# Memory keys computed between the loads and a reordered first mixer without a barrier, together with values beside ones as stationary operand and a mask matmul in the second mixer

## The chip, the cores and the metric

The kernel runs on all 8 NeuronCores of one Trainium2 chip. Each core does the same program on its own eighth of the data and exchanges nothing with the others. The metric is the device time of the slowest core in microseconds (us). Differences of less than about 0.5% cannot be told from no change here.

## What is computed

One inference step of a two-layer decoder with width 1024. A core has one prompt of 2048 tokens and 16 short samples of 8 new tokens each (128 tokens), each sample with 2048 cached tokens of its own.

```python
# every layer l
z = rmsnorm(h, g_mix[l]) @ w_in[l];  z_tok, z_mem = z[..., :512], z[..., 512:]
tok = pool_mix(...)        if l == 0    # trailing means over 2, 4, 8, 16 tokens, one 128x128 map per group
tok = fox_attention(...)   if l == 1    # causal, 8 heads of 64, logit += f_q - f_k
mo = mem_attention(rmsnorm(z_mem), mem_k[l], mem_v[l])   # 4 heads of 128 over 256 memory rows
h = h + concat(tok, mo) @ w_out[l]
h = h + swiglu(rmsnorm(h, g_ffn[l]), w_gu[l], w_down[l])
# after layer 0: keys, values and log-forget values once, for fox_attention of layer 1
```

For the prompt, the memory keys and values are computed from `mem_prompt` (256 rows: norm, a 1024x1024 projection for each layer, a norm of the keys) and are outputs too. For each sample they are read from HBM (`cmk`, `cmv`), as are its 16 pages of keys and values (`ck`, `cv`, found through a page table) and of log-forget values (`clf`).

## The kernel before

Everything is transposed: the stream `hT` is 5 tiles, channels on partitions, four prompt tiles of 512 tokens (0 to 3) and tile 4 with the 128 sample tokens. `TILE_ORDER` is (4, 0, 1, 2, 3). Each engine has its program written out by hand as a function (`pe`, `act`, `dve`, `pool`, `sp`), and all run in order; semaphores tie them. The stages are:

1. **Loads.** `sp` loads 17 blocks of x, then 2 of the memory prompt, 512 KB each, through three staging buffers `stg`; PE transposes each (L684). `pool` queues the two memory projections `wmkv` at the start.
2. **Memory keys and values.** For each layer and each half of the 256 rows (4 units): 16 matmuls (L696), a key norm that goes ACT, DVE, ACT, DVE, ACT, and 4 transposes (L704). Then `fence` (L405): every engine waits until all are done, since the first mixer's weights and buffers take the same room. Only then `pool` loads `w0in` and `w0out`.
3. **First mixer**, one tile after another: norm, input projection (L443), head norms of the memory queries, window sums on POOL (L1746) and DVE (L1465), the pooling map (L730), memory attention, output projection (L631). For tile 4 the memory attention is `mem_sample` (L485), for the 16 samples in turn: load keys `mks0` and values `mvs0` (one buffer each), transpose the keys (L494), copy them, scores (L505), exp, values (L517), divide.
4. **FFN 0**, then **keys and values** of all 17 blocks of 128 tokens (`project`, `keys`), then the **second mixer** for prompt tiles J = 0 to 3: norm, input projection, attention over 4J+4 key chunks for each of 8 heads, memory attention (`mem_prompt`), output projection; then **FFN 1**.

In the attention of tile J, `scores` makes a bank [128 keys, 512 queries] with one matmul whose contraction is 64 rows (L840), ACT takes the exponential to `PT` (L1188), POOL multiplies the 128x128 corner of a diagonal chunk with a triangle (`mask`, L1801), and PE multiplies with `PT` as stationary operand and 65 columns of `Vp` (64 values and a column of ones) as moving one: four matmuls (L860). Two banks (`LONG`) collect heads in turn. The result has tokens on partitions; DVE divides (L1609, L1613) to `otok`, and PE transposes it back (L880) behind the last head.

The samples' work of layer 1 is a stream of 144 steps (16 samples, each 8 steps of two pages and one of memory), driven by `slot()` on every engine. Slots stand between the other work: 2 for each block of the keys-and-values stage, 4 in each input projection, 4 in each `mem_prompt`, and one after every fourth block of the attention (8, 16, 24, 32 for J = 0 to 3). In slot s, PE does the values of step s-2 (L552, L555), transposes the keys of step s (L584) and does the scores of step s-1 (L598); DVE copies the keys (L1313) and adds the bias to `tmpS` (L1337); ACT takes the exponential to `Ps` (L1016); POOL gathers with

```python
load_values(s + 1)      # into Vr[n % 3], after the values of step n - 3
load_keys(s + 3)        # into Kr[n % 3], after the transposes of step n - 3
```

Of the kernel before, what the change touches and what calls it, by code (L numbers as in the profile page):

```python
# [6 lines left out]
F32 = mybir.dt.float32  # L7
# [6 lines left out]
D = 1024  # L14
# [130 lines left out]
def build_program(nphys=NPHYS, known=None):  # L145
# [64 lines left out]
    masks_b = sb("masks_b", [128, 128], BF16)  # L210
# [37 lines left out]
    a = [R0]  # L248
# [35 lines left out]
    Vp = [sb("Vp%d" % i, [128, 4, 8, 65], BF16, a) for i in range(4)]  # L284
    lfgs = [sb("lfg%d" % i, [128, 16, 8], F32, a) for i in range(2)]
    Ps = [sb("Ps%d" % i, [128, 192], BF16, a) for i in range(2)]
# [10 lines left out]
    otok = sb("otok", [128, 4, 8, 64], BF16, [place["xk"] + 4096])  # L297
# [6 lines left out]
    biasJ = sb("biasJ", [128, 16, 8], F32, a)  # L304

    Kr = [sb("Kr%d" % i, [128, 2, 512], BF16, [place["stg%d" % i] + 2048]) for i in range(3)]
    Xs = sb("Xs", [128, 8, NSAMP], BF16, [place["mkT0"]])
    Vr = [sb("Vr0", [128, 2, 512], BF16, [place["mvb0"]])] + [sb("Vr%d" % i, [128, 2, 512], BF16, a) for i in (1, 2)]
    KTg = [sb("KTg%d" % i, [128, 4, 2, 128], BF16, a) for i in range(2)]
    qbd = sb("qbd", [128, 4, BPC, 16], BF16, a)  # L310
    qTs = sb("qTs", [128, 4, NSAMP], BF16, a)
    qms1 = sb("qms1", [128, 4, NSAMP], BF16, a)
    tmpS = [sb("tmpS%d" % i, [128, 192], F32, a) for i in range(2)]
    biasbs = [sb("biasb%d" % i, [128, 17, 8], F32, a) for i in range(2)]

    CAT = {(0, i): xn[2 + k % 2] for k, i in enumerate(TILE_ORDER)}
# [12 lines left out]
    LOADS = [("x", i, t) for i in range(NT) for t in range(TILES[i][1] // 128)] + [("m", 0), ("m", 1)]  # L329
# [21 lines left out]
    for l in range(2):  # L351
        for mc in range(2):
            stg_use(("mv", l, mc))
            stg_use(("mk", l, mc))
# [30 lines left out]

    def step(n):
        return STEPS[n] if 0 <= n < len(STEPS) else (None, 0, 0)
# [23 lines left out]
    def pe(e):  # L411
        w = Eng(e)
        count = {"slot": 0}
# [46 lines left out]
        def mem_prompt(l, i):  # L460
# [24 lines left out]
        def mem_sample():  # L485
            for b in range(BPC):
                kt = ("mt", b)
                B.take(ALL, kt)
                w.wait_ge(*B.empty(kt))
                w.wait_ge(T.sem("mks"), 16 * (b + 1))  # L490
                for h in range(4):
                    for mc in range(2):
                        o = h * 256 + mc * 128
                        tr = e.transpose(B.tb(kt)[:, o:o + 128], mks0[:, mc, h * 128:(h + 1) * 128], ident_b)  # L494
                tr.then_inc(*B.full(kt))
                ks = ("mss", b)
                bk = B.take(ALL, ks)
                w.wait_ge(*B.empty(ks))
                w.wait_ge(*B.drained(kt))
                for h in range(4):  # L500
                    w.wait_ge(*B.drained(("ip", 0, 4, 4 + h)))
                for mc in range(2):
                    for h in range(4):
                        o = (mc * 4 + h) * 8
                        mm = e.matmul(bk[:, o:o + 8], lhsT=mksT0[:, h, mc * 128:(mc + 1) * 128],  # L505
                                      rhs=qm0[:, h, b * 8:(b + 1) * 8], start=True, stop=True)
                mm.then_inc(*B.full(ks))
                kn = ("mns", b)
                bk = B.take(ALL, kn)
                w.wait_ge(*B.empty(kn))  # L510
# [397 lines left out]
    def act(e):  # L908
# [54 lines left out]
        def mem_prompt(l, i):  # L963
# [13 lines left out]
            for h in range(4):  # L977
# [3 lines left out]
                if l:  # L981
                    slot()
# [1020 lines left out]
```

## Time and profile before

| | |
|---|---|
| median of 3 runs | 2669.36 us (2669.11 to 2681.46) |
| the profiled execution | 2673.76 us |
| its span, slowest core (all: 2648.4 to 2671.5) | 2671.5 us |
| PE busy (share of the span) | 2149.8 us (80%) |
| DVE, ACT, POOL busy | 980.5, 763.6, 457.2 us |
| mean granted TensorE clock | 0.804 |

The span is from the first to the last instruction of a core. "PE busy" counts matmuls from start to a modelled end, at whatever clock TensorE had; the granted clock is 1.00 at 2.4 GHz and 0.50 at 1.2 GHz, so a busy PE can be at half speed. Busy time of an engine counts only where others wait for it.

### The profile page before, as it was taken

To read this page: it belongs to the slowest core of one execution; us is meant where nothing else is said; L and a number is where in the kernel's file an instruction comes from. 1 tells how busy PE (TensorE), PEld (TensorE's weight loads), DVE (VectorE), ACT (ScalarE), POOL (GpSimd) and SP (SyncE) were. 2 spreads that over 40 slices of the span, in tenths; PEclk is the share of its full clock that TensorE was granted. 3 is DMA by queue.
4 is the path that set the end of the run, shared out by engine and by line. 5 is a ranking of instruction groups with operands and counts; after the bars stand their busy time and mean duration, and the time that the engine had idled before them with its cause. 6 is when DMAs were issued, how large, how long until landed. Compare 5 with 4: busy or idle time off the path is not lost.

```text
span 2671.5 us, 43446 instructions; the slowest of 8 cores (2648.4 to 2671.5 us)
## 1 busy us (share of the span) xinstructions
PE 2149.8 (80%) x15144; PEld 1122.7 (42%) x15144; DVE 980.5 (37%) x1945; ACT 763.6 (29%) x1567; POOL 457.2 (17%) x582
## 2 busy tenths in 40 slices
PE   4433666699999998666676787898799899999998
PEld 3122222244444443333334354455355544444445
DVE  1311333354324445444433323223322344433445
ACT  1212433340111011322234343444454441111012
POOL 0012000200000001121224252344244200000000
PEclk9655778799999999666675857656755799999999
DMA  8166000232133105354465364466666342123103
GB/s 216 56 104 87 1 0 1 32 55 37 21 48 48 25 1 89 59 92 90 90 112 81 57 90 72 67 95 97 85 101 97 57 64 32 23 41 48 24 1 135
DMA packets 130346, 168.90 MB, mean 63 GB/s; under 512 B 12140, under 2 KB 73708, under 8 KB 130139
## 3 DMA queue, kind: packets, MB, share of 16 engines
q0 software_dynamic: 115328, 134.39, 35.0%
q1 hardware_dynamic: 14811, 31.74, 3.3%
q8 instruction: 131, 2.15, 0.3%
q14 instruction: 76, 0.62, 0.1%
HBM read 278.90 MB, written 20.51 MB: 112 GB/s over the span
## 4 chain that ended last, share of the span: by engine, by line
PE 66%; issue 10%; ACT 9%; DVE 7%; DMA 5%; POOL 2%; ACTq 0%; DVEq 0%; SPq 0%; POOLq 0%; another core or an unknown queue 0%
PE bank L652 24%; PE bank L668 12%; PE bank L631 4%; PE bank L443 4%; PE bank L778 4%; PE bank L840 3%; PE bank L584 3%; PE bank L860 3%; DMA mks<-cmk 2%; DMA stg<-xp 2%; PE bank L421 2%; ACT PT L1188 2%; PE bank L552 2%; ACT rstd L930 1%; ACT xn L941 1%
## 5 line engine op out<-in xcount | busy, mean ns | idle before, releaser
L652 PE MATMUL bank<-xn,wgu 128*128 128x512 bf16 (+1 forms) x3520 | 654.1, 348 | 2.7 <-DVE xn L1229 2.5
L652 PEld LDWEIGHTS bank<-xn,wgu 128*128 128x128 bf16 x3520 | 316.4, 98 | 337.2 <-issue 6.6
L1282 DVE TENSOR_TENSOR hT<-bank,hT 128x512 f32<-128x512 f32 (+1 forms) x560 | 327.5, 607 | 118.4 <-PE bank L631 60.1
L1039 ACT ACTIVATE sg<-bank 128x512 f32<-128x512 f32 (+1 forms) x220 | 117.0, 533 | 800.5 <-PE bank L652 797.4
L668 PE MATMUL bank<-aT,wdn 128*128 128x512 bf16 (+1 forms) x1760 | 329.4, 348 | 1.2 <-DVE hT L1282 0.8
L1371 DVE TENSOR_TENSOR aT<-bank,sg 128x512 bf16<-128x512 f32 (+1 forms) x220 | 134.0, 611 | 483.9 <-PE bank L652 482.7
L668 PEld LDWEIGHTS bank<-aT,wdn 128*128 128x128 bf16 x1760 | 157.4, 98 | 169.6 <-issue 6.9
L1698 POOL DMA_INDIRECT Vr<-cv,idx x128 | 123.0, 961 | 491.5 <-PE bank L555 238.8
L1188 ACT ACTIVATE PT<-bank,biasJ 128x512 bf16<-128x512 f32 (+1 forms) x320 | 186.8, 617 | 61.2 <-PE bank L840 29.2
L1313 DVE COPY KTg<-bank 128x1024 bf16<-128x1024 bf16 x144 | 99.1, 688 | 264.1 <-PE bank L584 259.4
L840 PE MATMUL bank<-qT,KTp 64*128 64x512 bf16 (+1 forms) x320 | 171.5, 541 | 0.1
L1658 POOL DMA_DIRECT2D wgu<-w_gu x44 | 38.9, 890 | 702.8 <-PE bank L668 455.8
L860 PE MATMUL bank<-Vp,PT 128*128 128x65 bf16 x1088 | 117.0, 241 | 46.1 <-POOL PT L1801 36.1
L552 PE MATMUL bank<-Ps,Vr 128*64 128x8 bf16 x2048 | 76.2, 191 | 81.2 <-ACT Ps L1016 48.5
L1688 POOL DMA_INDIRECT Kr<-ck,idx x128 | 123.3, 963 | 86.2 <-PE bank L584 44.3
L860 PEld LDWEIGHTS bank<-Vp,PT 128*128 128x128 bf16 x1088 | 67.6, 120 | 166.4 <-issue 162.6
L584 PE MATMUL bank<-cb,Kr 128*128 128x128 bf16 x1152 | 132.9, 287 | 0.0
L1016 ACT ACTIVATE Ps<-tmpS 128x128 bf16<-128x128 f32 (+1 forms) x128 | 40.4, 316 | 287.5 <-DVE tmpS L1337 157.9
L552 PEld LDWEIGHTS bank<-Ps,Vr 128*64 128x64 bf16 x2048 | 66.0, 142 | 100.7 <-issue 94.9
L778 PE MATMUL bank<-wkv,xk 128*128 128x512 bf16 x256 | 96.7, 535 | 9.6 <-DVE xk L1229 4.6
L584 PEld LDWEIGHTS bank<-cb,Kr 128*128 128x128 bf16 x1152 | 98.9, 129 | 4.6
L443 PE MATMUL bank<-xn,w0in 128*128 128x512 bf16 (+1 forms) x320 | 78.8, 392 | 16.6 <-DVE xn L1229 15.5
(235 smaller groups left out, 2219.6 us busy)
## 6 DMA issues: line engine op xcount, KB each, us to landing
wgu<-w_gu POOLq DMA_DIRECT2D x44, 512.0 KB, 8.6
wdn<-w_down POOLq DMA_DIRECT2D x10, 1024.0 KB, 14.7
stg<-xp SPq DMA_DIRECT2D x16, 512.0 KB
y_p<-stg SPq DMA_DIRECT2D x16, 512.0 KB
wmkv<-w_mkv POOLq DMA_DIRECT2D x4, 1024.0 KB, 33.5
mks<-cmk POOLq DMA_DIRECT2D x16, 256.0 KB, 4.2
mvs<-cmv POOLq DMA_DIRECT2D x16, 256.0 KB, 4.3
vrp<-stg SPq DMA_DIRECT2D x16, 256.0 KB
```

The lines of the kernel that those rows point to most:

```text
L443: mm = e.matmul(bk[:, 0:n], lhsT=wt[:, kk, c * 128:(c + 1) * 128], rhs=X[:, kk, 0:n], start=kk == 0, stop=kk == 7)
L552: e.matmul(bk[hh * 64:(hh + 1) * 64, c * 8:(c + 1) * 8], lhsT=src, rhs=P[:, o:o + 8], start=j == 0 and r == 0 and h < 2, stop=r == 2, skip ...
L584: tr = e.transpose(B.tb(kt)[:, o:o + 128], Kr[n % 3][:, r, c * 128:(c + 1) * 128], ident_b)
L652: mm = e.matmul(bk[:, 0:n], lhsT=wgu[s][:, kk, half, jj * 128:(jj + 1) * 128], rhs=xn[i][:, kk, :], start=kk == 0, stop=kk == 7)
L668: mm = e.matmul(bk[:, 0:n], lhsT=wd[:, jj, c * 128:(c + 1) * 128], rhs=aT[i][:, jj, :], start=jj == 0, stop=jj == nj - 1)
L778: mm = e.matmul(bk[:, 0:m], lhsT=x[:, kk, cs], rhs=wt[:, kk, :], start=kk == 0, stop=kk == 7)
L840: e.matmul(bk[:, nq0:512], lhsT=KTp[kc // 4][hp, c, (kc % 4) * 128:(kc % 4 + 1) * 128], rhs=qT[hp, c, nq0:512], start=True, stop=True).the ...
L860: mm = e.matmul(acc[:, tq, :], lhsT=PT[PTS[(J, h, kc)]][:, tq * 128:(tq + 1) * 128], rhs=Vp[kc // 4][:, kc % 4, h, :], start=kc == 0 and t ...
L1188: e.activation(out=PT[PTS[(J, h, kc)]][:, nq0:512], in_=B.t(key)[:, nq0:512], func=AF.Exp, scale=0.125, bias=biasJ[:, kc, h:h + 1]).then_i ...
L1282: e.tensor_tensor(out=hT[i][:, c, :], in0=B.t(key)[:, 0:n], in1=hT[i][:, c, :], op=ALU.add).then_inc(*B.drain(key))
L1371: e.tensor_tensor(out=aT[i][:, 2 * jb + jj, :], in0=B.t(key)[:, 0:n], in1=sg[SGS[(l, j, i)]][:, 0:n], op=ALU.mult).then_inc(*B.drain(key))
L1688: e.indirect_dma_start(out=Kr[n % 3][:, :, :].rearrange("p r f -> p (r f)"), out_offset=None, in_=ck, in_offset=bass.IndirectOffsetOnAxis( ...
```

## The change

It touches four places.

**Loads and memory.** The memory prompt's two blocks and tile 4 are loaded first. The four memory units stand between the loads of x, with their results in buffers of their own (`mout`) rather than in the staging buffers. The fence is gone: `w0in` has its own room and is queued at the start, `w0out` once the second memory unit has been projected.

**First mixer.** Tile 4 gets its input projection only. Its 16 samples go through `slot0()`, one slot after each head of `mem_prompt(0, i)` and one after the next tile's norm (19 slots), with two buffers each for keys, transposed keys, values and probabilities. The pooling map of a prompt tile comes after its memory attention, and the norm of the next tile before its output projection. `out_proj(0, 4)` comes last but one.

**Second mixer.** The mask becomes a matmul that adds -1e9 above the diagonal into the scores bank; the POOL multiplication is gone. The value matmul has the values beside ones as stationary operand and `PT` as moving one, one matmul for each block; its bank holds the head's 64 channels on one half of the partitions and the sum of the exponentials on the other. ACT makes 1/sum with a logarithm and an exponential on 64 partitions (`den`), DVE multiplies straight into `X1` (`divide`). `otok` and its transposes are gone. `mem_prompt(1, J)` now comes before the attention.

**Samples of layer 1.** The values beside ones take more room, and the stream gives it up: `KTg`, `Ps`, `tmpS`, `biasb` and `lfg` have one buffer instead of two, `Vr` two instead of three. The values are gathered one slot later. Within a slot, PE does the scores before the transposes, and DVE `tmpS` before the key copy.

```diff
-        for ld in LOADS: ...              # pe: all loads, then the memory units, then
-        fence(e, w, "pe", 0)
+        load(LOADS[0:3])                  # the memory prompt and tile 4
+        norm(("mem",))
+        load(LOADS[3:7])
+        for u in range(4):
+            memory_project(*UNITS[u])
+            if u < 3:
+                load(LOADS[7 + 4 * u:11 + 4 * u])
+            else:
+                norm(("mix", 0, 4))
+            memory_keys(*UNITS[u])
...
-        for i in TILE_ORDER:
-            norm(("mix", 0, i))
-            in_proj(0, i, w0in)
...
+        in_proj(0, 4, w0in)
+        norm(("mix", 0, 0))
+        for i in range(4):
+            in_proj(0, i, w0in)
+            if i == 0:
+                pooled(4)
...
+            mem_scores(0, i, 0)
+            mem_prompt(0, i)              # slot0() after every head
+            pooled(i)
+            if i < 3:
+                norm(("mix", 0, i + 1))
+                slot0()
+            else:
...
+                out_proj(0, 4)
                 norm(("ffn", 0, 4))
                 norm(("ffn", 0, 0))
             out_proj(0, i)
...
+                if diagonal:              # in scores
+                    mm = e.matmul(bk[:, nq0:nq0 + 128], lhsT=ident_b, rhs=later_b[:, :], start=False, stop=True, ...)
+            mem_scores(1, J, 0)
+            mem_prompt(1, J)
...
-                for tq in range(nq0, 4):
-                    mm = e.matmul(acc[:, tq, :], lhsT=PT[PTS[(J, h, kc)]][:, tq * 128:(tq + 1) * 128],
-                                  rhs=Vp[kc // 4][:, kc % 4, h, :], ...)
+                mm = e.matmul(B.t(ka)[:, nq0:512], lhsT=value_weights(kc, h), rhs=PT[PTS[(J, h, kc)]][:, nq0:512],
+                              start=kc == 0, stop=kc == 4 * J + 3, skip_group_check=True)
...
+            def den(h):                   # act, two blocks behind the head's last
+                e.activation(out=rstds[s][lo:lo + 64, :], in_=B.t(ka)[64 - lo:128 - lo, :], func=AF.Ln, scale=1.0)
+                e.activation(out=rstds[s][lo:lo + 64, :], in_=rstds[s][lo:lo + 64, :], func=AF.Exp, scale=-1.0)
...
+            def divide(h):                # dve
+                e.tensor_tensor(out=X1[lo:lo + 64, h // 2, :], in0=B.t(ka)[lo:lo + 64, :], in1=rstds[...][lo:lo + 64, :], ...)
...
-            if kind and n >= 3:           # pool, load_values
-                w.wait_ge(*values_done(n - 3))
+            if kind and n >= 2:
+                w.wait_ge(*values_done(n - 2))
...
-            load_values(s + 1)            # pool, slot
+            load_values(s)
             load_keys(s + 3)
```

How the order of instructions moves, at three places. First PE in the first mixer, before: the end of the samples' loop (L494 transposes, L505 scores, L517 and L521 values), tile 4's output projection, and the next tile's norm and input projection.

```order
L494 MATMUL bank<-cb,mks_107 128x128 x8
L505 MATMUL bank<-qm_102,mksT_108 128x8 x8
L517 MATMUL bank<-Pms_111,mvs_109 128x8 x8
L521 MATMUL bank<-Pms_111,cb 128x32 x2
L631 MATMUL bank<-xn_55,w0out 128x128 x64
L421 MATMUL bank<-xn_56,cb 128x512 x8
L443 MATMUL bank<-xn_56,w0in 128x512 x48
```

PE after the change, from the last head of a prompt tile's memory attention (L485, L490) on: a slot with one sample's values (L517, L520), the transposes of the one two behind it (L532) and the scores of the one between (L544), then the pooling map (L764), the next tile's norm (L436), a slot, and the output projection (L654).

```order
L485 MATMUL bank<-Pm_113,mvb_61 128x512 x2
L490 MATMUL bank<-Pm_113,cb 128x512 x2
L517 MATMUL bank<-Pms_118,mvs_125 128x8 x8
L520 MATMUL bank<-Pms_118,cb 128x32 x2
L532 MATMUL bank<-cb,mks_121 128x128 x8
L544 MATMUL bank<-qms_116,mksT_122 128x8 x8
L764 MATMUL bank<-yT,wpl 128x512 x4
L436 MATMUL bank<-xn_57,cb 128x512 x8
L517 MATMUL bank<-Pms_117,mvs_124 128x8 x8
L520 MATMUL bank<-Pms_117,cb 128x32 x2
L532 MATMUL bank<-cb,mks_119 128x128 x8
L544 MATMUL bank<-qms_116,mksT_123 128x8 x8
L654 MATMUL bank<-xn_56,w0out 128x512 x64
```

The samples' chain of transposes, scores and values for one sample has become three links that stand in different slots, between the prompt's matmuls; the norm has moved ahead of the output projection.

Second, PE in the attention of J = 3, before: two of four blocks (scores L840, values L860 with `PT` stationary), then a slot.

```order
L840 MATMUL bank<-qT,KTp_125 128x512
L860 MATMUL bank<-Vp_128,PT_150 128x65 x4
L840 MATMUL bank<-qT,KTp_125 128x512
L860 MATMUL bank<-Vp_128,PT_151 128x65 x4
L552 MATMUL bank<-Ps_135,Vr_159 64x8 x8
L555 MATMUL bank<-Ps_135,cb 64x32 x2
L552 MATMUL bank<-Ps_135,Vr_159 64x8 x8
L555 MATMUL bank<-Ps_135,cb 64x32 x2
L584 MATMUL bank<-cb,Kr_154 128x128 x8
L598 MATMUL bank<-qbd,KTg_161 128x16 x8
```

The same place after the change (scores L881, values L902 with `PT` moving), the slot and the two blocks behind it; then a diagonal block with its mask matmul (L885).

```order
L881 MATMUL bank<-qT,KTp_139 128x512
L902 MATMUL bank<-PT_159,Vp_142 128x512
L575 MATMUL bank<-Ps,Vr_167 64x8 x8
L578 MATMUL bank<-Ps,cb 64x32 x2
L575 MATMUL bank<-Ps,Vr_167 64x8 x8
L578 MATMUL bank<-Ps,cb 64x32 x2
L610 MATMUL bank<-qbd,KTg 128x16 x8
L630 MATMUL bank<-cb,Kr_164 128x128 x8
L881 MATMUL bank<-qT,KTp_141 128x512
L885 MATMUL bank<-later_b,cb 128x128
L902 MATMUL bank<-PT_158,Vp_144 128x512
```

Four matmuls of 65 columns have become one of 512, `Ps` and `KTg` have lost their numbers, and the transposes stand behind the scores.

Third, POOL in the attention of J = 3, before: the mask multiplications (L1801) between the gathers of the sample stream.

```order
L1801 TENSOR_TENSOR PT_148<-PT_148,cb 128x128
L1801 TENSOR_TENSOR PT_149<-PT_149,cb 128x128
L1698 DMA Vr_158<-cv,idx_86 128x1024
L1688 DMA Kr_156<-ck,idx_86 128x1024
L1801 TENSOR_TENSOR PT_150<-PT_150,cb 128x128
```

After the change only the gathers are left on it.

```order
L1799 DMA Vr_167<-cv,idx_87 128x1024
L1789 DMA Kr_163<-ck,idx_87 128x1024
L1799 DMA Vr_168<-cv,idx_87 128x1024
L1789 DMA Kr_164<-ck,idx_87 128x1024
L1799 DMA Vr_167<-cv,idx_87 128x1024
```

## Rows read from the trace of the kernel before

**Rows 1.** The page's first part: busy us, share of the span, instructions.

```profile
PE 2149.8 (80%) x15144; PEld 1122.7 (42%) x15144; DVE 980.5 (37%) x1945; ACT 763.6 (29%) x1567; POOL 457.2 (17%) x582
```

**Rows 2.** Stretches, loads to FFN 0: length, busy us, clock, DMA share, GB/s.

```profile
0.00:20.00 20.00, 1.99 (x9) 1.65 (x10) 1.25 (x3) 1.87 (x2) 3.32 (x8) 1.00 0.85 188
20.00:73.00 53.00, 30.92 (x146) 25.68 (x146) 12.44 (x18) 11.59 (x22) 0.00 (x0) 0.93 0.83 211
73.00:127.00 54.00, 25.81 (x87) 9.89 (x86) 19.84 (x37) 14.15 (x37) 0.79 (x2) 0.69 0.11 39
127.00:146.00 19.00, 1.02 (x5) 1.05 (x6) 2.41 (x2) 0.60 (x3) 2.92 (x4) 0.50 0.96 158
146.00:173.00 27.00, 13.41 (x101) 10.41 (x99) 9.47 (x34) 7.15 (x23) 5.99 (x8) 0.63 0.56 91
173.00:264.00 91.00, 27.40 (x403) 21.77 (x404) 8.40 (x23) 17.78 (x54) 21.41 (x30) 0.50 0.65 92
264.00:272.00 8.00, 7.32 (x78) 6.72 (x77) 2.52 (x9) 4.58 (x10) 0.00 (x0) 0.57 0.01 3
...
340.00:407.00 67.00, 44.74 (x168) 16.99 (x167) 23.60 (x35) 24.73 (x44) 6.36 (x6) 0.80 0.00 0
...
472.00:550.00 78.00, 53.10 (x190) 20.05 (x189) 30.77 (x51) 28.95 (x57) 13.50 (x22) 0.76 0.22 28
550.00:1060.00 510.00, 500.22 (x2675) 240.10 (x2672) 223.09 (x380) 84.86 (x156) 30.20 (x35) 0.99 0.28 41
```

**Rows 3.** Groups of instructions by line: busy, mean ns, idle before.

```profile
L730 PE MATMUL bank<-yT,wpl 128*128 128x512 bf16 (+1 forms) x20 | 10.4, 519 | 63.7 <-DVE yT L1483 48.7 <-DVE yT L1481 14.9
...
L973 ACT ACTIVATE rstd<-bank 128x512 f32<-128x512 f32 x32 | 19.1, 596 | 4.4 <-PE bank L475 4.2
```

**Rows 4.** Stretches: keys and values; then the attention of J = 0 to 3.

```profile
1060.00:1375.00 315.00, 204.54 (x1830) 115.51 (x1830) 128.97 (x317) 91.88 (x263) 67.11 (x71) 0.67 0.48 86
1410.00:1452.00 42.00, 31.68 (x360) 20.59 (x360) 11.82 (x33) 17.04 (x39) 26.73 (x45) 0.50 0.54 79
1534.00:1618.00 84.00, 74.37 (x818) 46.09 (x818) 22.28 (x67) 39.13 (x78) 41.23 (x61) 0.50 0.60 90
1707.00:1837.00 130.00, 117.34 (x1272) 71.35 (x1272) 30.99 (x90) 62.34 (x119) 58.13 (x80) 0.50 0.63 94
1916.00:2087.00 171.00, 160.14 (x1722) 96.87 (x1722) 40.19 (x114) 84.81 (x159) 73.72 (x95) 0.50 0.74 105
```

**Rows 5.** Timeline of PE in J = 3: blocks, then a slot's first and last row.

```profile
1922.85 0.61 PE L840 MATMUL bank<-qT,KTp 64*128 64x512 bf16 x1
1923.39 0.40 PE L860 MATMUL bank<-Vp,PT 128*128 128x65 bf16 x4
1923.72 0.61 PE L840 MATMUL bank<-qT,KTp 64*128 64x512 bf16 x1
...
1930.89 0.38 PE L552 MATMUL bank<-Ps,Vr 128*64 128x8 bf16 x8
...
1932.70 0.39 PE L840 MATMUL bank<-qT,KTp 64*128 64x256 bf16 x1
```

**Rows 6.** Timeline in J = 1: a slot at full clock, and 8 matmuls of 512 columns.

```profile
1497.07 0.29 PE L552 MATMUL bank<-Ps,Vr 128*64 128x8 bf16 x8
...
1497.95 0.35 PE L598 MATMUL bank<-qbd,KTg 128*128 128x16 bf16 x8
...
1511.12 1.89 PE L443 MATMUL bank<-X,w1in 128*128 128x512 bf16 x8
```

**Rows 7.** Timeline of ACT in J = 3: four blocks on end.

```profile
1929.00 2.53 ACT L1188 ACTIVATE PT<-bank,biasJ 128x512 bf16<-128x512 f32 x4
```

**Rows 8.** Stretches of J = 3: into the attention, and behind it.

```profile
1905.00:1910.00 5.00, 3.71 (x51) 1.94 (x49) 2.84 (x7) 2.36 (x6) 2.33 (x3) 1.00 0.37 46
1910.00:1915.00 5.00, 2.35 (x5) 0.47 (x5) 1.33 (x4) 3.14 (x6) 3.18 (x4) 0.76 1.07 141
...
2095.00:2100.00 5.00, 3.92 (x79) 2.68 (x79) 1.49 (x3) 3.14 (x7) 1.76 (x3) 1.00 0.68 105
```

**Rows 9.** Waits of PE, second mixer: us in total, times, longest.

```profile
PE bank L860 <- POOL PT L1801: 36.1, 37, 3.0
```

**Rows 10.** DMA issues: KB each, median us to landing.

```profile
mvs<-cmv POOLq DMA_DIRECT2D x16, 256.0 KB, 4.3
```

More of the change, by code:

```diff
@@ L412, in pe @@
         w = Eng(e)
-        count = {"slot": 0}
+        count = {"slot": 0, "slot0": 0}
         def norm(u):
@@ L712, in pe @@
             key = ("sp", hb, 0)
-            bk = B.take(ALL, key)
+            bk = B.take(WIDE, key)
             w.wait_ge(*B.empty(key))
@@ L909, in act @@
         w = Eng(e)
-        count = {"slot": 0}
+        count = {"slot": 0, "slot0": 0}
         def h_ready(u, kk):
@@ L1073, in act, with projected @@
+        load(LOADS[0:3])
+        norm(("mem",))
+        load(LOADS[3:7])
+        for u in range(4):
+            memory_project(u)
+            if u < 3:
+                load(LOADS[7 + 4 * u:11 + 4 * u])
+            else:
+                norm(("mix", 0, 4))
+            memory_keys(u)
+        def projected(i):
             n = TILES[i][1]
-            norm(("mix", 0, i), B.filled(("op", 0, TILE_ORDER[k - 2], 7)) if k >= 2 else None)
             for c in range(8):
@@ L1093, in act @@
                 e.activation(out=CAT[(0, i)][:, g, 0:n], in_=B.t(key)[:, 0:n], func=AF.Identity, scale=vcol(V_PSC + g)).then_inc(*B.drain(key))
-            if i == 4:
+        projected(4)
+        norm(("mix", 0, 0))
+        for i in range(4):
+            projected(i)
+            if i == 0:
+                pooled(4)
                 for hb in range(2):
@@ L1221, in dve @@
         w = Eng(e)
-        count = {"slot": 0}
+        count = {"slot": 0, "slot0": 0}
         def norm(u):
@@ L1417, in dve @@
+        e.memset(zes[:, :, :, :], 0.0).then_inc(*T.inc("zes0", 0))
+        load(LOADS[0:3])
+        memory_norm(0)
+        load(LOADS[3:7])
+        for u in range(4):
+            memory_project(u)
+            if u < 3:
+                load(LOADS[7 + 4 * u:11 + 4 * u])
+            memory_keys(u)
+            if u == 3:
+                norm(("mix", 0, 4))
+        w.wait_ge(*B.filled(("mvb", 1, 1)))
         e.memset(zte[:, :, :], 0.0).then_inc(*T.inc("zte0", 0))
-        e.memset(zes[:, :, :, :], 0.0).then_inc(*T.inc("zes0", 0))
@@ new lines, in dve @@
+        projected(4)
+        for g in range(4):
+            pool_mean(4, g)
+        for g in range(4):
+            e.tensor_copy(out=zst[:, g, :].rearrange("p (b j) -> p b j", b=BPC), in_=zes[:, g, :, 9:24]).then_inc(*T.inc("zst", g))
+        norm(("mix", 0, 0))
+        for i in range(4):
+            projected(i)
+            mem_prompt(0, i)
+            if i == 3:
+                w.wait_ge(*B.filled(("zs", 1)))
+                e.tensor_copy(out=zst[:, :, 0:15], in_=zte[:, :, 513:528]).then_inc(*T.inc("tail", 3))
+            else:
+                w.wait_ge(*T.at("y", (i, 3)))
+                e.tensor_copy(out=zte[:, :, 0:16], in_=zte[:, :, 512:528]).then_inc(*T.inc("tail", i))
+            if i < 3:
+                norm(("mix", 0, i + 1))
+                slot0()
+            else:
+                out_proj(0, 4)
@@ L1644, in pool @@
         w = Eng(e)
-        count = {"slot": 0}
+        count = {"slot": 0, "slot0": 0}
         def load_sq(name, dst, w_ap):
```

792 lines of the change are left out of this document (402 added, 390 removed).

## The prediction

> **What bounds the kernel now.** I read four views, in this order: the page's first part, a table of stretches cut at the program's stages, the groups by line with what ended the idle time before them, and timelines of PE and ACT inside the attention.
>
> The first part says that PE is busy for 80% of the span and that no other engine passes 37% [rows 1]. That is an average, and the stretches take it apart [rows 2]. Up to 73 us the core waits for DMA: its share is 0.83 to 0.85 and PE has next to nothing in the first 20 us. From 73 to 127 the four memory units run as a serial chain of PE, ACT and DVE, with the DMA share down at 0.11. From 127 to 146 DMA is full again while PE has 1.0 us of work: this is `w0in`, which the fence held back. Tile 4 takes 27 us, then its 16 samples 91 us, of which PE is busy 27.4; the rest is each sample's transfer and chain, one after another. `out_proj(0, 4)` takes 8 us. The four prompt tiles take from 272 to 550, 278 us; in the one shown PE works 44.7 of 67 us. FFN 0 keeps PE at 500 of 510 us with a clock of 0.99, and nothing in it is changed (nor in FFN 1).
>
> Keys and values take 315 us with PE busy 205. The attention of J = 0 to 3 takes 42 + 84 + 130 + 171 = 427 us, for 8 + 16 + 24 + 32 = 80 slots, 5.3 us each, with PE busy 75% to 94%, at a clock of 0.50 throughout [rows 4]. The timeline agrees: a block (L840 with L860) is 0.87 us, from 1922.85 to 1923.72, and a slot 1.81, from 1930.89 to 1932.70 [rows 5]; 4 x 0.87 + 1.81 = 5.29. So PE at half clock sets the pace there. ACT, with 2.53 us for four blocks [rows 7], has room.
>
> The sums below stand against the span, 2671.5 us. The profiled execution took 2673.8 and the median of the runs is 2669.4, so a predicted span is taken as the time less 2.
>
> **Term 1, loads and first mixer: -161 us.** Before, tile 4's norm begins at 146. After, what must come in first is what came in before, 20 x 188 + 53 x 211 = 14.9 MB by 73 us [rows 2], and with it `w0in` and `w0out` (1024 x 1024 x 2 bytes, 2.1 MB each) and a share of the memory outputs, 0.5 MB: 19.6 MB. At 206 GB/s, between the two rows, that is 95 us. Three of the four memory units stand between the loads and go under this transfer; the last is left, a quarter of 54, 13.5 us. Tile 4 begins at about 109. Its norm stands ahead of the last memory keys and its memory attention is gone from this place, so 27 becomes about 22; I take 131 for its end. `out_proj(0, 4)` keeps its 8 us wherever it stands.
>
> The 16 samples' own time of 91 us goes. Their PE work does not: 27.4 / 16 = 1.7 us for each of 19 slots (the last ones do less), 32 us over the four tiles. From the tiles comes what PE waited for. The pooling map waited 63.7 us over five tiles [rows 3], 12.7 each, for the window sums; behind the memory attention they have time. PE's idle time in the tile shown is 67 - 44.7 = 22.3, so 9.6 are left beside these 12.7, and most of that is the norm's chain, which now lies under the output projection of the tile before: I take 8. In full that makes 278 - 4 x (12.7 + 8) + 32 = 227. I do not believe all of it: a `slot0()` is itself a wait for a copy on DVE and an exponential on ACT that these engines also owe to the prompt, and POOL's sums share the queue with the samples' loads. I take about half of the net gain, 250. FFN 0 then begins at 131 + 8 + 250 = 389, not 550.
> The bounds: full gain 227, and the loads a few us shorter, make -185; tiles that grow on account of the slots, to 75 us each (300), make -111.
>
> **Term 2, attention of the second mixer: -142 us, and -8 around it.** Two things happen to PE. At an unchanged clock the block costs about what it did: two matmuls of 512 columns at half clock are 2 x 0.43 = 0.86 against 0.87 (the 0.43 is 512 columns at 1.2 GHz; at full clock L443 shows 1.89 / 8 = 0.24 [rows 6]). The fewer matmuls then buy nothing. What goes is the wait for POOL's mask, 36.1 us in 37 waits [rows 9]; the mask matmul that takes its place is 128 columns, 32 x 4 of them at 0.1 us, and part of what the short diagonal blocks save. That version of the attention takes 427 - 37 = 390.
>
> The other thing is the clock. In the attention it stands at 0.50 though PE is nearly always busy [rows 4], and it stands at 0.99 in FFN 0, whose matmuls use 128 rows and up to 512 columns, with PE just as busy [rows 2]. Into J = 3 it is 1.00 in `mem_prompt`'s neighbourhood before 1910, then PE does 2.35 of 5 us and the mean is 0.76, then 0.50 for 171 us, and 1.00 again right behind the attention, in `mem_prompt` [rows 8]. So what differs between the two levels is not how busy PE is but with what: 65-column matmuls, each behind its own weight load (PEld is 61% of PE's time there, 48% in FFN 0). After the change half of the big matmuls move from 65 to 512 columns, `mem_prompt`, which ran at 1.00, stands directly ahead, and the gap at 1910 to 1915 is filled by it. I take 1.00 as the likelier; no row of before shows this mix, so both levels are carried as cases.
>
> At full clock PE needs 4 x 2 x 0.24 + 1.23 for the slot (1497.07 to 1497.95 + 0.35 [rows 6]) = 3.1 us. Now ACT is the longer: 2.53 for four blocks [rows 7], the slot's exponential (192 columns; less than a block's 0.63; I take 0.4), and `den`. Its two activations on 64 partitions x 512 are nearest to L973, 596 ns [rows 3]: 1.2 us for each head, which is 1.2 / (J + 1) for each slot. With 0.2 us of waits that is 3.7 for J = 1, 3.5 for J = 2 and 3.4 for J = 3. J = 0 has only short diagonal blocks but a `den` for every slot and, before, 25% of PE's time idle [rows 4]; I take 3.9. Sum: 8 x 3.9 + 16 x 3.7 + 24 x 3.5 + 32 x 3.4 = 283, against 427: -144, I take -142. The 8 us beside it: the stall at the attention's head, 2.65 us of the 5 from 1910 to 1915 [rows 8], and 8 transposes with their copy behind the last head go; a last `den` and `divide` (about 2.5 us) come; net 2 for each J.
> Bounds of `den`: free if it lies in ACT's gaps (slots of 3.1, PE's bound, total -30 more), and twice the row if the two activations stand in each other's way and the exponentials' (about +1.2 us a head, 38 us for 32 heads).
>
> **Term 3, keys and values, and the rest: -5 us.** In the samples' stream `tmpS` now comes before the key copy, so scores reach ACT earlier; PE waits less for `Ps` within 315 us. Against it stand single buffers and the gather one slot later: 256 KB land in 4.3 us in the steady case [rows 10], and two slots are over 6 us even at the new pace, and some 14 in this stage. No row prices the one against the other; I take -5, with -20 and +15 as ends.
>
> Total: 2671.5 - 161 - 142 - 8 - 5 = 2355.5, **2355 us**.
>
> **The rivals.**
> *The clock stays at 0.50 in the attention.* For it: scores still contract over 64 rows, and every slot has 8 transposes and 26 narrow matmuls. Against it: the neighbouring stretches at 1.00 [rows 8] do slots too. It gives 390 in place of 283: 2355 + 107 = 2462, say **2460**. The Trainium skill has a rule for this side, in *TensorE: Matmul & The Clock Gate*, Part 4: a transpose "doesn't count as PE-busy the same way" for the clock. By that rule the slots' transposes would hold the clock down, and the time would be this 2460. The samples' stretch from 173 to 264, mostly transposes, did stand at 0.50, but PE was also idle 70% of it [rows 2], so it does not settle it; and J = 3's tail at 1.00 with 79 matmuls in 5 us, slots among them, speaks against.
>
> *The gathers become the bound.* A slot moves 0.5 MB; at 3.5 us that is 150 GB/s. The attention shows 105 and at its peak 141 [rows 4, 8], with 211 in the loads [rows 2]. At 125 to 141 a slot is 3.7 to 4.2 us: 80 x 0.2 to 0.7, so 2370 to 2410, **2395** in the middle.
>
> *The first mixer's tiles grow* to 75 us each because of the slots between them: 2355 + 50, with a little of the loads, **2415**.
>
> *Slower than before.* One mechanism: with one `KTg`, `Ps` and `tmpS` and two `Vr`, each of the 144 steps becomes a round trip of PE, DVE, ACT and a gather. To eat 328 us it must cost 2.3 us more in each, or make each of the 80 attention slots 7.6 us, that is, a gather must take 15 us to land, two slots. The row says 4.3 [rows 10]. If so, **over 2683**.
>
> *The change does nothing that lasts:* the loads' gain would have to be given back and the clock to stay. I see no place that gives 150 us back, since FFN 0 begins when the mixer ends.
>
> **The numbers.** Forecast 0.66; clock stays low 0.14; gathers 0.09; tiles grow 0.06; slower 0.03; no change 0.02. The likeliest one's own range is 2300 to 2415: terms 1 and 3 at their ends give about -45 and +65, `den` -30 and +38, seldom together. The range for 8 in 10 reaches down to 2285 (full gain of the first mixer and PE's 3.1 us slots) and up to 2465, to take in the low clock. A measurement here tells 0.5%, 13 us, from no change. Faster holds all cases but the last two: 0.95; same 0.02; slower 0.03.
>
> **What would show it.** Right: the first `gu` of FFN 0 at 385 to 400 us; the memory units' matmuls between the load transposes; no stretch with full DMA and idle PE ahead of `w0in`; a clock of 1.0 in all four attention bodies; slots 3.4 to 3.9 us apart with ACT over 85% busy; no waits of PE for POOL's `PT`; keys and values still about 310 us. Wrong: a clock of 0.5 in the attention with slots of 4.9 us (then the first rival); PE waiting for `Vr` or `Kr` with landings above 7 us (the second); tiles of 75 us with PE waiting for `mks` or the copies of the keys (the third); PE waiting for `Ps` in every slot (the slower one).

## The result and the profile after

The changed kernel takes 2530.0 us (median of 4 runs, 2528.0 to 2530.8) against 2670.6 in the same session: a ratio of 0.946, 95% interval 0.944 to 0.949. It is faster, by 140 us, not by the 315 that were forecast, and 65 us outside the range. In some runs of these kernels the cores of one die stood at a lower granted clock and took longer; medians and ratios leave such runs out, and e9 is read on its undisturbed die.

The page's first part and the stretches of the changed kernel, on its slowest core (2525.6 us), to be laid beside [rows 1, 2, 4]; the columns are the same.

```profile
PE 2194.5 (87%) x14440; PEld 1064.6 (42%) x14440; DVE 995.8 (39%) x1929; ACT 796.3 (32%) x1587; POOL 402.4 (16%) x454
```

```profile
20.00:100.00 80.00, 43.24 (x205) 28.66 (x203) 26.34 (x48) 19.63 (x44) 1.49 (x2) 0.80 1.00 217
100.00:116.00 16.00, 9.04 (x40) 5.01 (x41) 6.66 (x16) 5.96 (x18) 0.75 (x1) 0.71 0.23 57
116.00:136.00 20.00, 10.63 (x79) 6.31 (x77) 9.56 (x29) 9.03 (x24) 6.00 (x8) 0.67 0.14 21
136.00:205.00 69.00, 54.66 (x284) 24.05 (x284) 32.19 (x61) 27.54 (x54) 13.62 (x16) 0.78 0.31 48
205.00:266.00 61.00, 48.16 (x300) 22.61 (x299) 28.14 (x50) 26.07 (x49) 13.61 (x16) 0.86 0.31 44
...
394.00:894.00 500.00, 494.26 (x2661) 237.62 (x2659) 219.16 (x374) 80.49 (x148) 27.00 (x32) 1.00 0.30 40
```

```profile
894.00:1201.00 307.00, 202.16 (x1832) 112.62 (x1829) 136.31 (x322) 90.98 (x263) 68.38 (x72) 0.70 0.49 89
...
1253.00:1292.00 39.00, 37.18 (x346) 18.53 (x347) 13.43 (x32) 24.90 (x51) 14.16 (x16) 0.53 0.64 100
1375.00:1463.00 88.00, 87.50 (x702) 38.21 (x702) 22.21 (x50) 50.30 (x92) 29.66 (x33) 0.50 0.59 92
1548.00:1687.00 139.00, 138.00 (x1069) 58.24 (x1067) 34.52 (x87) 75.44 (x134) 46.62 (x51) 0.50 0.62 92
1771.00:1959.00 188.00, 187.27 (x1421) 77.90 (x1419) 42.41 (x103) 100.01 (x174) 59.46 (x64) 0.50 0.59 89
```

Up to FFN 0 all goes as forecast. The memory units lie under a full DMA queue (20 to 100 us, DMA share 1.00), tile 4 is through at 136, a prompt tile takes 61 us, and FFN 0 begins at 394 (393 in the mean of the eight cores, where it was 551).

The attention is another matter: 39 + 88 + 139 + 188 = 454 us where it was 427. (The windows are rounded. From each tile's first value matmul to the end of its last, the eight cores have 452 to 453 us where they had 421 to 429; all lengths from here on are cut that way.) It got *slower*, its clock is still 0.50, and PE is busy for 95% to over 99% of it instead of 75% to 94%. POOL's mask waits are gone, and so is all other idle time; PE simply has more to do. The timeline of PE in J = 3 shows it, a slot and the blocks behind it, and under it the weight loads of the same blocks (start, us).

```profile
1871.00 0.38 PE L575 MATMUL bank<-Ps,Vr 128*64 128x8 bf16 x8
...
1872.83 0.60 PE L881 MATMUL bank<-qT,KTp 64*128 64x512 bf16 x1
1873.37 0.61 PE L902 MATMUL bank<-PT,Vp 128*128 128x512 bf16 x1
1873.91 0.61 PE L881 MATMUL bank<-qT,KTp 64*128 64x512 bf16 x1
...
1877.15 0.38 PE L575 MATMUL bank<-Ps,Vr 128*64 128x8 bf16 x8
```

```profile
1873.36 0.10 PEld L902 LDWEIGHTS bank<-PT,Vp 128*128 128x128 bf16 x1 [0.44 <-issue]
1873.90 0.10 PEld L881 LDWEIGHTS bank<-qT,KTp 64*128 64x128 bf16 x1 [0.44 <-issue]
```

A block is 1.08 us, from 1872.83 to 1873.91: 0.54 for the scores and 0.54 for the values. Before it was 0.54 and 0.33 [rows 5]. Each weight load stands at the very start of its own matmul; none is done ahead. A slot with four full blocks takes 6.15 us, from 1871.00 to 1877.15.

In the mean of the eight cores the span falls by 141.5 us: loads and first mixer -158.6, FFN 0 with the keys and values -12.5, attention +28.6, the rest of the second mixer +3.5, FFN 1 and the end -2.5.

### The profile page after: what moved, and what is told of

Read it like the earlier page. It is cut to its first block, busy times and chain, and to the rows that moved or that the text cites. A ratio compares the mean times of both kernels' runs of the same rounds, so it can differ in the third digit from the quotient of the medians.

```text
span 2525.6 us, 41697 instructions; the slowest of 8 cores (2517.3 to 2525.6 us)
## 1 busy us (share of the span) xinstructions
PE 2194.5 (87%) x14440; PEld 1064.6 (42%) x14440; DVE 995.8 (39%) x1929; ACT 796.3 (32%) x1587; POOL 402.4 (16%) x454
## 4 chain that ended last, share of the span: by engine, by line
PE 76%; ACT 7%; issue 6%; DVE 6%; DMA 3%; POOL 1%; DVEq 0%; ACTq 0%; SPq 0%; POOLq 0%; another core or an unknown queue 0%
PE bank L675 25%; PE bank L691 12%; PE bank L881 6%; PE bank L902 5%; PE bank L654 5%; PE bank L818 4%; PE bank L630 3%; PE bank L458 3%; PE bank L436 2%; PE bank L575 2%; ACT rstd L956 2%; DMA stg<-xp 1%; PE bank L610 1%; PE bank L885 1%; ACT sq L977 1%
## 5 line engine op out<-in xcount | busy, mean ns | idle before, releaser
L1231 ACT ACTIVATE PT<-bank,biasJ 128x512 bf16<-128x512 f32 (+1 forms) x320 | 195.3, 622 | 126.7 <-PE bank L881 66.0
L902 PE MATMUL bank<-PT,Vp 128*128 128x512 bf16 (+1 forms) x320 | 175.8, 552 | 3.9 <-ACT PT L1231 2.9
L881 PE MATMUL bank<-qT,KTp 64*128 64x512 bf16 (+1 forms) x320 | 170.3, 534 | 2.6 <-DVE X L1313 2.6
L1386 DVE SCALAR_TENSOR_TENSOR tmpS<-bank,biasb 128x128 f32<-128x128 f32 (+1 forms) x128 | 38.0, 297 | 213.4 <-PE bank L610 211.2
L1283 DVE SCALAR_TENSOR_TENSOR xn<-hT,vecs,rstd 128x512 bf16<-128x512 f32 (+1 forms) x120 | 71.2, 665 | 57.7 <-ACT rstd L958 57.7
```

The source lines that it names most:

```text
L881: mm = e.matmul(bk[:, nq0:512], lhsT=KTp[kc // 4][hp, c, (kc % 4) * 128:(kc % 4 + 1) * 128], rhs=qT[hp, c, nq0:512], start=True, stop=not ...
L902: mm = e.matmul(B.t(ka)[:, nq0:512], lhsT=value_weights(kc, h), rhs=PT[PTS[(J, h, kc)]][:, nq0:512], start=kc == 0, stop=kc == 4 * J + 3, ...
L1231: e.activation(out=PT[PTS[(J, h, kc)]][:, nq0:512], in_=B.t(key)[:, nq0:512], func=AF.Exp, scale=0.125, bias=biasJ[:, kc, h:h + 1]).then_i ...
```

## The experiments

Times are medians of the runs compared. The ratio is to the kernel before on the same chip. The last two columns have the lowest and the highest of the profiled run's cores, the clock for each of the four tiles; the kernel before has 421 to 429 us at 0.50.

| | us | ratio (95%) | attention, us | its clock |
|---|---|---|---|---|
| changed kernel | 2530 | 0.946 (0.944 to 0.949) | 452 to 453 | 0.50 to 0.53 |
| e1 old values | 2481 | 0.929 (0.925 to 0.932) | 399 to 402 | 0.50 to 0.54 |
| e2 old values, mask on POOL | 2502 | 0.936 (0.933 to 0.940) | 419 to 421 | 0.50 |
| e3 scores over 128 rows | 2397 | 0.898 (0.894 to 0.901) | 291 to 316 | 0.88 to 1.00 |
| e4 no transposes | 2529 | 0.947 (0.943 to 0.951) | 452 to 454 | 0.50 to 0.53 |
| e5 padded queries | 2405 | 0.903 (0.887 to 0.918) | 296 to 319 | 0.73 to 1.00 |
| e6 padded, old values | 2414 | 0.900 (0.897 to 0.903) | 291 to 321 | 0.68 to 0.95 |
| e7 before, 128 rows | 2625 | 0.980 (0.975 to 0.985) | 372 to 380 | 0.54 to 0.84 |
| e8 mask on POOL | 2541 | 0.947 (0.944 to 0.950) | 461 to 463 | 0.50 |
| e9 old slot order | 2554 | 0.957 (0.954 to 0.960) | 453 | 0.50 |
| e10 memory behind | 2509 | 0.940 (0.937 to 0.943) | 453 | 0.50 |
| e11 = e5 + memory behind | 2392 | 0.896 (0.895 to 0.897) | 301 to 327 | 0.75 to 0.95 |
| e12 = e6 + memory behind | 2400 | 0.901 (0.899 to 0.902) | 299 to 328 | 0.74 to 0.92 |

The four kernels e5 to e8 ran where the kernel before took some 10 us more, so with the others they are compared by ratio or by the attention's length.

**e1: the value matmuls of before.**

```diff
-                mm = e.matmul(B.t(ka)[:, nq0:512], lhsT=value_weights(kc, h), rhs=PT[...][:, nq0:512], ...)
+                for tq in range(nq0, 4):
+                    mm = e.matmul(acc[:, tq, :], lhsT=PT[...][:, tq * 128:(tq + 1) * 128], rhs=Vp[kc // 4][:, kc % 4, h, :], ...)
```

> The changed kernel with the 65-column value matmuls of before (PT stationary, otok, its 8 transposes and reciprocals on DVE), the mask matmul and all else kept. Theory A (at half clock a full block's values take 0.54 us with 512 moving columns against 0.33 with 4 x 65): 192 full blocks save 0.21 us each, 128 diagonal ones 0.13 on average, 57 us, less about 2 us for each J for transposes and their copy: 2530 - 57 + 8 = 2481 us, slots of J = 3 about 4.9 us against 5.85. Theory B (the samples' single buffers and the later gather make each slot wait): the attention stays at about 454 us and the time at 2525 to 2540.

Measured 2481. The attention falls from 453 to 401 in the mean, and the first rows of a block are those of before:

```profile
1801.01 0.60 PE L881 MATMUL bank<-qT,KTp 64*128 64x512 bf16 x1
1801.54 0.40 PE L904 MATMUL bank<-Vp,PT 128*128 128x65 bf16 x4
1801.88 0.61 PE L881 MATMUL bank<-qT,KTp 64*128 64x512 bf16 x1
```

0.87 us again. The samples' single buffers and the later gather are in this kernel too, and it does not wait for them: theory B is out.

**e2: the mask on POOL as well.** The matmul with `later_b` goes, and POOL's multiplication with its wait comes back.

> As e1_old_values, and the mask back on POOL instead of the mask matmul: both parts of the second mixer's change undone, only mem_prompt ahead of the attention and the samples' buffers remain. Theory A: the 128 mask matmuls go (0.107 us each, 14 us) and POOL's waits come back (36 us before): 2481 + 22 = 2503 us. If PE had other work under POOL's waits: 2470. Theory B: 2525 to 2560, since nothing of the samples' stream is undone.

Measured 2502, 20 us behind e1. With the old values the mask matmul is worth 20 us, all of it in the attention (401 and 420 us in the mean); the new values lose 49 (e1 against the changed kernel).

**e8: the mask on POOL with the new values.**

> The changed kernel with the mask on POOL again and the new value matmuls kept. Theory A: 14 us of mask matmuls go, POOL's waits come back; by e2 against e1 that is +20: 2550 us. If the longer value matmuls cover POOL's part: 2516 to 2530 us.

Measured 2541, at a ratio that cannot be told from the changed kernel's. The traces can: its attention takes 461 to 463 us on the eight cores, for 452 to 453. So the mask matmul gains here too, but 10 us, not 20: the longer value matmuls would cover part of POOL's work, which is argued and not shown.

**e3: scores over 128 rows.** Nothing but the rows of two operands is changed; each logit is then the sum of two heads'.

```diff
-                mm = e.matmul(bk[:, nq0:512], lhsT=KTp[kc // 4][hp, c, ...], rhs=qT[hp, c, nq0:512], ...)
+                mm = e.matmul(bk[:, nq0:512], lhsT=KTp[kc // 4][:, c, ...], rhs=qT[:, c, nq0:512], ...)
```

> The changed kernel with the scores contracting over all 128 rows of KTp and qT instead of the head's 64 (the logits are then the sum of two heads' logits, so this part of the computation is changed). Nothing else moves, and the number of matmuls and columns is the same. Theory C (the half-filled scores hold the clock at 0.50 in the attention): the clock is 1.00 there, slots take 3.4 to 3.9 us, the time is about 2530 - (454 - 283) = 2360 us. Theory D (something else of the mix holds it, the slots' transposes for one): clock 0.50, time within 10 us of 2530.

Measured 2397. This is the run that decides. The same matmuls in the same order, and the attention of J = 0 to 3 on the slowest core:

```profile
1256.00:1286.00 30.00, 23.33 (x348) 16.59 (x348) 12.81 (x32) 24.21 (x52) 14.56 (x16) 0.89 0.88 124
1364.00:1427.00 63.00, 51.00 (x704) 30.36 (x701) 21.90 (x51) 47.05 (x93) 29.64 (x32) 0.93 0.86 130
1512.00:1612.00 100.00, 80.98 (x1069) 46.06 (x1068) 33.65 (x87) 68.84 (x134) 46.06 (x50) 0.91 0.85 127
1695.00:1821.00 126.00, 105.07 (x1421) 58.87 (x1419) 40.89 (x104) 90.11 (x174) 59.49 (x64) 0.96 0.88 132
```

319 us by these windows, and 316 cut exactly. On core 4, where J = 3 stood at 1.00 throughout, that tile took 117 us for 32 slots, 3.7 each, and the four 291. The run holds a second finding. At 1696.6 this kernel is at half clock for a moment:

```profile
1696.62 0.63 PE L881 MATMUL bank<-qT,KTp 128*128 128x512 bf16 x1
1697.05 0.63 PE L902 MATMUL bank<-PT,Vp 128*128 128x512 bf16 x1
1697.47 0.63 PE L881 MATMUL bank<-qT,KTp 128*128 128x512 bf16 x1
```

```profile
1696.79 0.10 PEld L902 LDWEIGHTS bank<-PT,Vp 128*128 128x128 bf16 x1 [0.35 <-issue]
1697.05 0.15 PEld L881 LDWEIGHTS bank<-qT,KTp 128*128 128x128 bf16 x1 [0.15 <-issue]
```

Here each matmul takes 0.43, not 0.54, and the weights for the matmul at 1697.05 are loaded at 1696.79, under the one before. Scores of 64 rows thus cost twice: they keep this mix at half clock, and the weight loads on either side of them, 0.11 us each, are not hidden. The two always went together here: no run shows whether it is the half-filled rows or the loads in the open that hold the clock. The open loads are there at full clock too, as a short moment at 1.00 in the changed kernel shows, at the head of J = 0:

```profile
1253.79 0.38 PE L902 MATMUL bank<-PT,Vp 128*128 128x512 bf16 x1 [1.18 <-ACT PT L1231]
1254.10 0.23 PE L881 MATMUL bank<-qT,KTp 64*128 64x128 bf16 x1
...
1254.58 0.39 PE L881 MATMUL bank<-qT,KTp 64*128 64x512 bf16 x1
1254.90 0.23 PE L885 MATMUL bank<-later_b,cb 128*128 128x128 bf16 x1
```

From start to start 512 columns take 0.31 and 0.32 us there, where e3 has 0.22 on core 4.

**e4: no transposes in the slots**, two ordinary matmuls of 512 columns in place of eight transposes.

```diff
-                        tr = e.transpose(B.tb(kt)[:, o:o + 128], Kr[n % 3][:, r, c * 128:(c + 1) * 128], ident_b)
+                    tr = e.matmul(B.t(kt)[:, :], lhsT=ident_b, rhs=Kr[n % 3][:, r, :], start=True, stop=True)
```

> The changed kernel with the 8 transposes of a slot of layer 1 replaced by two ordinary matmuls of 512 columns (the identity stationary, the gathered keys moving; the keys of the samples' pages are then not transposed, so the samples' scores are changed): the same 1024 columns on PE. Theory D (the transposes hold the clock down): clock 1.00 in the attention, about 2360 us. Theory C: clock 0.50, and the slot about as long as it was, 6 weight loads less (0.1 us each at most, half a us a slot): 2490 to 2530 us.

Measured 2529, and the attention of J = 3:

```profile
1769.00:1956.00 187.00, 185.44 (x1230) 57.66 (x1228) 42.61 (x103) 99.69 (x173) 60.25 (x65) 0.51 0.61 91
```

PEld fell from 78 to 58 us and nothing else moved. The transposes do not hold the clock; e3 has them all and stands at 0.88 to 1.00.

**e5: the same as e3 with the right result.** Each head's queries stand in a buffer of their own with zeros in the other head's 64 rows. The buffers fit into `qT` and the free lower halves of two staging buffers; DVE writes each in two halves.

```diff
+    qz = [sb("qz%d" % c, [128, 2, 512], BF16, [p]) for c, p in
+          enumerate((place["qT"], place["qT"] + 2048, place["stg0"], place["stg1"]))]
...
-                              rhs=qT[hp, c, nq0:512], ...)
+                              rhs=qz[c][:, h % 2, nq0:512], ...)        # lhsT: all 128 rows of KTp
```

> The changed kernel with the scores contracting over 128 rows and the right result: each head's queries stand beside zeros in the other head's 64 rows (a second buffer of queries, written by DVE in two halves, 4 operations more for each J). Theory C: the clock is high in the attention as in e3_rows128, and the time 2400 us, up to 10 more for the DVE operations ahead of the attention. Theory D' (the zeros in half the moving operand count like missing rows): clock 0.50, 2530 to 2540 us.

Measured 2405 (ratio 0.903, a wide interval: two runs took 2404 and 2405, the third 2438). The clock is high again, so D' is out: for the clock, zeros do much as data do.

**e6: e5 with the values of before.**

> e5_padded with the 65-column value matmuls of before. If the scores alone decide the clock: 1.00, PE needs about 3.1 us a slot and ACT 2.9, since den is gone from it (1.2 us a head); slots of J = 3 at 3.4 to 3.6 us against 3.7 in e3, 2375 to 2395 us. If the 512-column values are needed too: clock 0.50 and the time of e1, 2484 us.

Measured 2414, neither of the two numbers. The clock is 0.82 to 0.95 in J = 1 to 3, under the 0.90 to 1.00 of e5, so the value form has a part in it, a small one: the attention takes 307 us in the mean of the cores in both.

**e7: the kernel before with scores over 128 rows.** The same edit as in e3.

> The kernel before with the scores over 128 rows (the logits are the sum of two heads', so that part of the computation is changed); values of 65 columns, mask on POOL. If the scores alone decide the clock: 1.00 in the attention, slots of about 3.7 us with POOL's mask waits, 80 x 1.6 us less: 2545 us. If it takes the 512-column values too: 0.50 and 2670 us.

Measured 2625, a miss, so 128 rows alone do not give the high clock in every mix: J = 0 and 1 stay at 0.54 to 0.61 and J = 2 and 3 reach 0.74 to 0.84. This kernel differs from e6 in the mask on POOL, the place of the memory attention and the samples' slots (and in zeros for the other head's queries). In J = 1 its PE is busy 56 of 78 us:

```profile
1526.00:1604.00 78.00, 56.32 (x806) 43.21 (x817) 22.69 (x67) 38.74 (x78) 40.15 (x60) 0.55 0.65 95
```

Which of the three costs it the clock was not taken apart; e12 excludes the memory's place.

**e9: the order in a slot as before**, on PE the transposes ahead of the scores, on DVE the copy of the keys ahead of `tmpS`.

> The changed kernel with the order within a slot of before: PE transposes step s ahead of the scores of step s-1, DVE copies the keys ahead of tmpS. Theory E (the 12 us by which keys and values got shorter come from scores and tmpS reaching ACT earlier): FFN 0's begin to the first in_proj of the second mixer is 819 us again instead of 807, and the time about 2542 us. Rival (they come from the first mixer's end or from the other layout of the values): that stretch stays within 3 us of 807 and the time at 2530.

Measured 2554, more than expected. On core 4 FFN 0 with the keys and values (to the second mixer's first `in_proj`) takes 815 us against 807, and the second mixer, FFN 1 excluded, 805.5 against 793.0, with the attention at 453 in both. So the new order is worth 8 us in the one place and 12 in the slots of `in_proj` and `mem_prompt`, which theory E had left out.

**e10: the memory attention behind.** `mem_scores` and `mem_prompt(1, J)` stand after the last head again, on PE, ACT and DVE.

> The changed kernel with mem_prompt of the second mixer behind the attention again. Outside of its attention bodies the second mixer took 333 us after and 339 before. If mem_prompt's place made that difference: 339 and 2536 us. If the dropped transposes and copies of otok made it: 333 and 2530. The clock in the attention stays at 0.50 to 0.54 in both; if the memory attention ahead had been what could lift it, it is lower in J = 0 (0.50 instead of 0.54), 2 us more.

Measured 2509, 21 us *faster* than the changed kernel; both expectations missed. The trace shows two places. PE in the changed kernel on the way into J = 3, all of it at `mem_prompt`:

```profile
1744.86 0.38 PE L444 MATMUL bank<-sq,cb 128*128 128x512 bf16 x1 [2.04 <-ACT sq L977]
...
1747.88 1.01 PE L485 MATMUL bank<-Pm,mvb 128*128 128x512 bf16 x2 [1.77 <-DVE qm L1301]
...
1752.36 0.38 PE L575 MATMUL bank<-Ps,Vr 128*64 128x8 bf16 x8 [2.61 <-DVE Ps L1365]
...
1764.62 0.38 PE L575 MATMUL bank<-Ps,Vr 128*64 128x8 bf16 x8 [3.67 <-DMA Vr<-cv,idx]
```

The memory queries are the last that `in_proj` makes, and a memory attention right behind it waits for their norms; with those waits in it the clock falls, and its slots wait for the samples' chain and once for a gather. The attention needs only the first half of the norms and covers the others. (J = 0's clock did fall, from 0.53 to 0.50, and it took 39 us as before.) The second place is the output projection of J = 2, in the changed kernel and in e10:

```profile
1689.00:1707.00 18.00, 16.91 (x65) 6.58 (x63) 6.22 (x9) 1.29 (x3) 1.54 (x2) 0.81 0.25 38
```

```profile
1683.00:1697.00 14.00, 14.00 (x71) 6.39 (x68) 6.33 (x10) 0.41 (x2) 2.74 (x3) 1.00 0.52 76
```

Behind the attention the projection begins at half clock; behind `mem_prompt` it has 1.00. It took 19, 19 and 18 us for J = 0 to 2, and 15, 14 and 14 in e10: 13 of the 21 us. The clock is not all of it: behind the attention the projection also waits for the last head's `divide`, 4.4 us over these three tiles, and in J = 2:

```profile
1691.35 15.56 PE L654 MATMUL bank<-X,w1out 128*128 128x512 bf16 x61 [1.00 <-DVE X L1709]
```

**e11 and e12: both gains together.**

> e5_padded with mem_prompt behind the attention. By e10 the memory attention behind saves 21 us when the attention is at half clock; that came from waits for the memory queries' norms that the attention covers and from the clock they cost. If this adds up with the padded queries: 2385 us. If the attention needs the memory attention ahead of it for its high clock, the clock in J = 0 and 1 falls below e5's (0.74 to 0.95) and the time stays at 2400 to 2430.

> e6_old_values_padded with mem_prompt behind the attention (the transposes of otok between its first scores and its first values, as before). Additive: 2414 - 21 = 2393 us. Its clock stood at 0.68 to 0.92 in the attention of e6; if it falls to 0.50 without the memory attention ahead, 2460.

Measured 2392 and 2400, 7 us more than adding up gives in both. e11 is the fastest kernel with the right result here: 10% under the kernel before and, by the ratios (0.896 against 0.946), 5% under the changed one. Its attention keeps 0.75 to 0.95 without the memory attention ahead of it. But the place of the memory attention adds little to that. The medians fell by 13 and 14 us, and e5 and e6 ran where the kernel before took some 10 us more; by the ratio e12 is where e6 was (0.901 and 0.900), and e5's interval is too wide to tell. In the traces the rest of the second mixer is 19 and 17 us shorter than in e5 and e6 (means of the cores), as in e10, but the attention is 7 us longer, 315 and 314 for 307.

## Why the prediction was wrong

**Loads and first mixer: right.** -161 was said, -159 came in the mean of the cores. The pieces agree: the last memory unit's projection at 102 to 107 us, tile 4 out at 136 for 131, the four tiles with `out_proj(0, 4)` 258 us for 8 + 250. Half of the net gain was a guess, and a good one; what the other half would have been was not tested.

**The clock in the attention: wrong, and worth 170 us.** The failed step is "I take 1.00 as the likelier". The working counted what had changed (values from 65 to 512 columns, `mem_prompt` directly ahead, the gap filled) and gave no weight to what had not: the scores, half of the big matmuls, with 64 of 128 rows, which only the first rival names. e3 changes only that and gets 0.88 to 1.00, with 291 us on core 4 for the 283 of the working. None of the reasons given had the part named. Wide values with 64 rows stayed at 0.50, and 65-column values with padded queries reached 0.68 to 0.95 (e6). `mem_prompt` ahead did little (e11 stays high without it). It had been read wrongly too: the row at 1.00 before 1910 [rows 8] is the input projection (L443), and `mem_prompt`, put ahead of the attention, waits and stood at 0.72 to 0.80 itself.
The price at full clock had an error of its own that the low clock hid. The 0.24 is of matmuls over 128 rows. By the 0.31 and 0.32 above, a block with scores of 64 rows takes 0.63 us, and a slot 4 x 0.63 + 1.23 = 3.75 us on PE, more than the 3.4 to 3.7 put on ACT: for the 72 slots of J = 1 to 3 up to 18 us more, an estimate.

**The rival had the right mechanism and a wrong price.** It was given 0.14 and 2460; the time was 2530. Of its two reasons the scores held, the transposes and narrow matmuls did not. The Trainium skill's rule that stood beside it (*TensorE: Matmul & The Clock Gate*, Part 4, transposes not counting as busy in the same way) led to the right side for another reason: with the transposes gone, e4 has 0.51.

**The block at half clock: wrong by 0.22 us.** The step is "At an unchanged clock the block costs about what it did", with 2 x 0.43 = 0.86 against 0.87. The agreement was chance. [rows 5] had the answer: from 1922.85 to 1923.39 the scores alone took 0.54, which leaves 0.33 for the four value matmuls. One matmul in their place takes 0.54 as well. So 260 columns became 512, and 0.87 became 1.08: 192 full blocks by 0.21 are 40 us, the 128 diagonal ones were put at 17, and e1 measured 52 for both in the attention. The 36 us of POOL's waits were priced about rightly. The mask matmuls, set against what the short diagonal blocks save, came to nothing, though 128 of them by 0.107 are 14: e2 against e1 shows 20 for 36 - 14 = 22. By the runs, in the mean of the cores, the attention's 424 us become 420 with `mem_prompt` ahead and the single buffers (e2), 401 with the mask matmul (e1) and 453 with the new values.
Why 0.54 and not 0.43 is what the loads show: next to a matmul of 64 rows the weight load stands in the open. The Trainium skill (*TensorE: Matmul & The Clock Gate*, Part 2, the step on LDWEIGHTS) has the next weights loaded while the running matmul works if the row groups do not conflict or the load goes to the background buffer. e3 agrees (load at 1696.79, matmul at 1697.05); beside scores of 64 rows the load is not ahead (load at 1873.36, matmul at 1873.37).

**Around the attention: wrong in sign.** -8 was said, +3.5 came. The order in the slots, which had been counted for keys and values only, gave 12 of gain (e9), and `mem_prompt` ahead, counted as a gain, cost 20 (e10). That leaves some 4 us of gain for what had been priced at 8 (the stall at the attention's head and the transposes behind it, less the last `den` and `divide`), and no run takes them apart.

**Keys and values: -12 for -5**, inside its bounds; 8 of it are the order in the slot (e9).

**The other rivals.** The gathers do not bind (PE waited 3.7 us for `Vr`, once, in the second mixer), the tiles did not grow, and the single buffers cost nothing that shows: e2, with the blocks of before, has 419 to 421 us of attention for 421 to 429.

**The ends of the range.** The ends of terms 1 and 3 add up to -39 and +70, not -45 and +65. It changed nothing.

## What to carry to other kernels

Before a matmul is given more columns to have fewer instructions, count columns at the clock it will really have, start to start from the trace; a sum that agrees with a row only in total is not yet read. When TensorE is busy and still at half clock, look for the operand that fills half of its rows: here zeros in the other half turned 453 us into 296 to 319, though in the kernel before 128 rows did less (e7). And an independent block of work goes where its inputs have long been ready and where what follows profits from the clock it leaves behind; measure it again after each other gain, for the 21 us it was worth alone did not all add to the padded queries.

## What the runs showed of the hardware that was not expected

- PE busy for over 99% of 188 us stood at 0.50; in e3, with 128 instead of 64 rows in the scores and the same instructions, J = 3 stood at 0.92 to 1.00 on the eight cores, with PE busy 83% of 126 us on core 3, and in e5, where the added rows meet zeros, at 0.91 to 1.00.
- Start to start, 512 columns take 0.43 us at half clock among matmuls of 128 rows and 0.54 next to one of 64 (e3, changed kernel); at full clock 0.22 and 0.31 to 0.32 (the same two).
- Two plain matmuls in the place of a slot's eight transposes made no difference to the clock (0.51 and 0.50).
- Rows of 128 are not enough by themselves: with 65-column values, the mask on POOL and the slots of before, J = 0 and 1 stayed at 0.54 to 0.61 (e7).
